# Passing from the expert rows to the attention: first-block gates, queries, keys and values among the last six rows, two weight blocks loaded during the last twelve

**Trace summary.** The page is one execution under the profiler, slowest core; times in us unless marked ns, Lnnn a source line. Parts: engine busy times, 40 slices in busy tenths (PEclk is TensorE's granted clock), DMA queues, the critical chain, the costliest instruction groups (busy, mean ns, idle before and its releaser), DMA issues.

```text
span 3549.5 us, 53022 instructions
## 1 busy us (share of the span) xinstructions
PE 2807.5 (79%) x19100; PEld 1671.1 (47%) x19100; DVE 2222.0 (63%) x5078; ACT 1398.5 (39%) x3589; POOL 851.2 (24%) x780
## 2 busy tenths in 40 slices
PE   4987898788776887786665977777757989999998
PEld 3877344243222433332033822222214889877997
DVE  5854766868777666768835367777775246513276
ACT  1212443434434434443326134444434347523275
POOL 0000443334334333433400033344442000000000
PEclk8988999999888998887676989899878999999999
DMA  8888999999999999999968599999996335432353
GB/s 330 302 313 324 395 420 420 420 420 414 420 420 387 420 413 415 414 413 393 353 253 277 193 420 421 420 414 421 419 416 268 134 115 189 160 116 110 126 188 126
DMA packets 177181, 1152.87 MB, mean 325 GB/s; under 512 B 21892, under 2 KB 30508, under 8 KB 43324
## 3 DMA queue, kind: packets, MB, share of 16 engines
q0 software_dynamic: 111632, 810.60, 55.6%
q1 hardware_dynamic: 59132, 321.70, 24.4%
q10 hardware_dynamic: 6192, 17.67, 1.3%
HBM read 1128.60 MB, written 21.27 MB: 324 GB/s over the span
## 4 chain that ended last, share of the span: by engine, by line
PE 41%; DMA 35%; DVE 10%; issue 6%; ACT 5%; POOL 1%; SPq 1%; ACTq 0%; another core or an unknown queue 0%; DVEq 0%; POOLq 0%
DMA AR<-in_peer_uv,AR 31%; PE PS L2889 11%; PE PS L1306 7%; DVE AR L1494 4%; PE PS L1264 3%; DMA W<-in_ada_w 3%; PE PS L658 3%; PE PS L3387 2%; DVE AR L1469 2%; PE PS L388 2%; PE PS L2058 2%; POOL AR L1518 1%; PE PS L519 1%; PE PS L2692 1%; PE PS L1922 1%
## 5 line engine op out<-in xcount | busy, mean ns | idle before, releaser
L1306 PE MATMUL PS<-AR 64*64 64x512 f32 x6144 | 987.8, 723 | 498.2 <-ACT AR L1380 492.6
L1494 DVE CUSTOM_DVE_ANT_0 AR<-AR,H 128x1024 f32<-128x1024 f32 x768 | 938.8, 1225 | 542.5 <-DMA AR<-in_peer_uv,AR 522.3
L1518 POOL DMA_INDIRECT AR<-in_peer_uv,AR x768 | 846.6, 1102 | 1629.9 <-PE PS L1306 1153.0
L1306 PEld LDWEIGHTS PS<-AR 64*64 64x64 f32 x6144 | 180.7, 148 | 945.4 <-ACT AR L1380 829.6
L1375 ACT ACTIVATE SM<-SM 128x1 f32<-128x1 f32 x768 | 155.5, 202 | 1170.3 <-DVE SM L1494 1160.3
L1264 PE MATMUL PS<-HT,W 128*128 128x256 f32 x1280 | 428.5, 440 | 0.0
L1264 PEld LDWEIGHTS PS<-HT,W 128*128 128x128 f32 x1280 | 217.6, 200 | 426.6 <-issue 414.8
L1380 ACT ACTIVATE AR<-AR,SM 128x64 f32<-128x64 f32 x768 | 267.2, 348 | 25.5 <-PE PS L1306 0.4
L2889 PE MATMUL PS<-XP,WP 128*128 128x256 f32 x2112 | 261.3, 286 | 6.6 <-ACT AR L3063 3.5
L2889 PEld LDWEIGHTS PS<-XP,WP 128*128 128x128 f32 x2112 | 260.2, 195 | 8.9 <-DVE WP L3086 3.8
L1377 ACT ACTIVATE SM<-SM 128x1 f32<-128x1 f32 x768 | 226.2, 295 | 24.9
(11 more groups left out here) (407 smaller groups left out, 3360.0 us busy)
## 6 DMA issues: line engine op xcount, KB each, us to landing
W<-in_ada_w SPq DMA_DIRECT2D x48, 1024.0 KB, 15.9
W<-in_peer_w_q SPq DMA_DIRECT2D x44, 1024.0 KB, 9.5
W<-in_ffn_out SPq DMA_DIRECT2D x22, 1024.0 KB, 4.8
W<-in_ffn_gate SPq DMA_DIRECT2D x20, 1024.0 KB
W<-in_ffn_val SPq DMA_DIRECT2D x20, 1024.0 KB
W<-in_cm_w_in SPq DMA_DIRECT2D x16, 1024.0 KB, 7.9
AR<-min_scr SPq DMA_DIRECT2D x16, 1024.0 KB, 6.6
AR<-in_peer_uv,AR POOLq DMA_INDIRECT x768
```

Of the source, the lines that this page charges most:

```text
L1306: mm = pe.matmul(PS[c * self.HP:(c + 1) * self.HP, 4 + (u % 2) * 2 + half, :], self.DIAG[rows_, r % 4, :], self.UV[rows_, r % RING, D + c ...
L1494: v.tensor_tensor_reduce(rows_, rows_, H[:, self.tb(u), :], 1.0, 0.0, ALU.mult, ALU.add, self.ACTV[:, u % 2, k:k + 1]).then_inc(u_used.sem, 1)
L1518: g.indirect_dma_start(out=self.UV[:, r % RING, :], out_offset=None, in_=t["peer_uv"], in_offset=bass.IndirectOffsetOnAxis(ap=self.IDS[:, ...
```

**Old kernel.**

- time, median of 3 runs: 3545.65 us
- the profiled execution: span: 3549.5 us
- busy: PE: 2807.5 us (79%)
- busy: DVE: 2222.0 us (63%)
- busy: ACT: 1398.5 us (39%)
- DMA, mean over the span: 325 GB/s
- chain that ended last: PE 41%, DMA 35%, DVE 10%
- the last expert row on DVE starts at: 2710.70 us

**Task.**

```python
def _peer(h, w_q, sub_keys, u_tab, v_tab):
    ...
        ue = jnp.take(u_tab, ids, axis=0)
        ve = jnp.take(v_tab, ids, axis=0)
        act = jax.nn.gelu(jnp.einsum("nd,nhkd->nhk", hb, ue).astype(jnp.float32))
        return jnp.einsum("nhk,nhkd->nd", (g * act).astype(hb.dtype), ve)

def first_block(...):
    ...
        x = x + g2 * _peer(_modulate(_rmsnorm(x, norm2_g[i]), sh2, sc2), ...)
    ...
    return _rmsnorm(x, final_g)

# second block: x = x + fox_mixer(rmsnorm(x, fox_norm[layer]), ...)
def fox_mixer(h, w_in, b_f, w_out):
    proj = h @ w_in
    qkv = proj[..., :3 * FOX_WIDTH].reshape(b, s_len, 3, FOX_HEADS, FOX_HEAD_DIM)
    q, k, v = qkv[:, :, 0], qkv[:, :, 1], qkv[:, :, 2]
    logf = jax.nn.log_sigmoid((proj[..., 3 * FOX_WIDTH:] + b_f).astype(jnp.float32))
    cum = jnp.cumsum(logf, axis=1)
    ...
```

**Modification.** Two loads wait for twelve rows less. The work on block 0 for the attention is turned into a generator, and it is taken one step at a time behind each of the last six rows instead of behind the last. The steps of `Ends` for block 0 begin one row earlier and stand closer together; those for block 1 run behind the last row as they did.

```diff
@@ class Ends, act
-                    yield from until("act", self.row0 + 3 * n)
+                    yield from until("act", self.row0 + 2 * n)
...
-                    yield from until("act", self.row0 + 3 * n + 1)
+                    yield from until("act", self.row0 + 2 * n + 1)
...
-                yield from until("act", self.row0 + 8)
+                yield from until("act", self.row0 + 5)
@@ class Ends, dve
-                    yield from until("dve", self.row0 + 3 * n)
+                    yield from until("dve", self.row0 + 2 * n)
...
-                    yield from until("dve", self.row0 + 3 * n + 1)
+                    yield from until("dve", self.row0 + 2 * n + 1)
@@ class Ends, pe
-                yield from until("pe", self.row0 + 7)
+                yield from until("pe", self.row0 + 5)
@@
-        ends = Ends(2 * HEADS * TOPK - TOPK + 5)
+        ends = Ends(2 * HEADS * TOPK - TOPK + 4)
@@ first_pe
-            peer1.pe(ends.pe(0), lambda: drain(norm2d.pe((1,))))
-            first_chunk["fox_rows"]()
+
+            def rows_ahead():
+                yield from ends.pe(0)
+                yield from first_chunk["fox_rows"](ends.row0 + 6)
+
+            peer1.pe(rows_ahead(), lambda: drain(norm2d.pe((1,))))
             drain(ends.pe(1))
@@ fox, sync
-                sp.wait_ge(u_used.sem, peer1.uu + peer1.rows)
+                sp.wait_ge(u_used.sem, peer1.uu + peer1.rows - 12)
                 load(0, uw[0], t["fox_qk"][0])
                 load(2, uw[2], t["fox_v"][0])
+                sp.wait_ge(u_used.sem, peer1.uu + peer1.rows)
                 load(1, uw[1], t["fox_qk"][1])
@@ fox, first_queries and first_values, behind each matmul
+                        yield from until("pe", row0 + (i * KT + k + 1) / 6)
...
+                    yield from until("pe", row0 + (k + 1) / 3)
@@ fox
-            def first_rows():
+            def first_rows(row0):
+                yield from until("pe", row0)
                 pe.wait_ge(n_ht.sem, ht_at - 2)
                 pe.wait_ge(par_in, 32)
                 pe.wait_ge(sums_taken.sem, st)
                 first_gates(0)
-                first_queries(0)
-                first_values(0)
+                yield from until("pe", row0 + 1)
+                yield from first_queries(0, row0 + 1)
+                yield from first_values(0, row0 + 4)
@@ fox, pe_
-                first_queries(1)
+                drain(first_queries(1))
                 cumulate()
-                first_values(1)
+                drain(first_values(1))
```

More of the change, by code:

```diff
@@ L2643, in first_gates, with first_queries @@
                     mm.then_inc(f_sums, 1)
-            def first_queries(tb):
+            def first_queries(tb, row0=0):
                 pe.wait_ge(w_full[0], (uw[0] + 1) * 16)
@@ L2650, in first_queries, with first_values @@
                                        HT[:, k, tb * P:(tb + 1) * P], start=(k == 0), stop=(k == KT - 1))
-                if tb:
-                    mm.then_inc(w_used[0], 1)
-            def first_values(tb):
+                        if tb and i and k == KT - 1:
+                            mm.then_inc(w_used[0], 1)
+                        yield from until("pe", row0 + (i * KT + k + 1) / 6)
+            def first_values(tb, row0=0):
                 pe.wait_ge(w_full[2], (uw[2] + 1) * 16)
@@ L2658, in first_values @@
                                    W[:, 2, k * COLS:(k + 1) * COLS], start=(k == 0), stop=(k == KT - 1))
-                if tb:
-                    mm.then_inc(w_used[2], 1)
+                    if tb and k == KT - 1:
+                        mm.then_inc(w_used[2], 1)
+                    yield from until("pe", row0 + (k + 1) / 3)
             def cumulate():
```

**After the run.** The kernel needs nearly the same time, 0.28% more.

The kernel with the change takes 3552.1 us (median of 10 runs, 3545.93 to 3555.61), the kernel before 3537.08 us (median of 10, 3531.03 to 3546.23). The ratio is 1.0028, 95% interval 1.0016 to 1.0040: slower by 0.28%, which is 9.9 us of 3537.08. (Medians of the kernel before taken beside later runs were 3540.71 and 3543.44 us, so a median of its own wanders by some us. The two medians of ten stand 15.0 us apart, more than the ratio says; its interval is 5.7 to 14.1 us. The ratio is the measure.)

A forecast was written before the change was run, and what follows sets the result against it. It took the kernel as bound by its transfers until the experts' last rows. Its terms, +4.9 - 2.1 + 2.5 + 0.2 = +5.5 us on 3545.65, gave about 3551 us, 8 times in 10 between 3542 and 3557.

The forecast's parts named there:

- likeliest case: Whole kernel: time within 0.2% of the kernel before, chance 0.54.
- The traffic of the two weight blocks: Among the last gathers: 2.1 MB at 422 GB/s, no gap to hide it, last row about 4.9 us later.
- The gain at the turns: Second block's turns, behind the last row: no longer wait behind the values on TensorE, 2.1 us gained.
- The 4.8 us of landing: Behind the last row: the weights' landing goes, but another chain runs there, so only about 2 us can be gained.
- the passes between the rows: Last rows: query and value passes mostly fit behind slower gathers, first block's norm moves earlier; 0.2 us counted.
- a way to a slower end: Rows 252 to 255: passes at half clock delay the last rows 3 us, 3554 us or more; over 0.2% slower, 0.34.
- the clock: Behind the last row: TensorE idles some 8 us, slow stretch falls on second block's queries and values, about 2.5 us.

**Why the prediction was right in its time and wrong in its terms.**

The kernel became slower by 0.28% (1.0016 to 1.0040), about 9.9 us. The main cause is two costs of about 5 us each against a gain of 2 us: two weight blocks loaded among the last gathers, in a stretch with no room for transfers, and a fall of TensorE's clock onto work that sets the end. The work was also brought forward to where TensorE, as it was placed, had no room, while the chain that sets the end behind it, the sum and two norms of the second token block, stayed where it was. In numbers, counted from row 244 of the 256 expert rows to the first projection of the attention's rounds: +4.97 us for the last eleven rows, +1.80 us for a late end of the last row on TensorE, -2.04 us at the turns (transposes) of block 1, the second token block, +5.23 us for TensorE at the half clock; together +9.97 us. These terms are read from one profiled execution of each kernel.

The prediction said 3551 us, within 3542 to 3557, and the median is 3552.1 us. Its likeliest case was a change within 0.2%, from a sum of +5.5 us; the measured 0.28% lies beyond that bound, though its interval reaches down to 0.16%. It had the direction; the sum was too small by 4.4 us, in two of its four terms. That the time came within 1.1 us is luck: the 5.5 us were added to 3545.65 us, the median of the first three runs before, which lies 8.6 us above the median of all ten (3537.08 us). From there the same sum gives 3542.6 us, 9.5 us short of what was measured.

**The traffic of the two weight blocks, said to be 4.9 us, was right: 4.97 us.** With only the two loads moved twelve rows forward and nothing else changed, the rows from 244 to 255 took 32.29 us against 27.32 us; with the loads cut to 8 KB each they took 27.48 us. DMA was busy 1.01 of the time at 422 GB/s before, and 2.1 MB at that rate are 5.0 us. It shows in the trace as two gathers, one behind the other, that take about 5.0 us each instead of 2.48 us (the second comes 4.98 us behind the first): while both queues have work, the gathers get about half. The Trainium skill says in "DMA: Bandwidth & Descriptors", section "Queues, rings and completion order", that each DMA engine takes turns between the queue rows that have work; the trace agrees, by the 4.98 us against 2.48 us.

**The gain at the turns, said to be 2.1 us, was right: 2.04 us.** Before, the turns of block 1 waited behind the values of block 0; now they start 1.34 us, instead of 3.38 us, after VectorE begins H, the normed block 1. But freeing TensorE of block 0's work was not what this needed: with the two loads moved and nothing else, the turns followed after 1.34 us too, because the queries of block 0 ran at full clock (3.82 us instead of 6.56 us). The 2 us before the change were a price of the slow stretch in those queries. The 4.8 us of landing that the change hides were beside the path, as said: with the loads moved and cut to almost nothing and no other part of the change, the whole gained 0.4 us by the trace, and its ratio was 0.9996 (0.9987 to 1.0006).

**The step that failed first is the passes between the rows, put at 0.2 us: they cost 1.80 us.** The prediction let them fit behind gathers that come slower. But the two loads delay the gathers up to row 247, and behind it the rows come about 2.5 us apart again. There TensorE has to do, in order, the turns of block 0 (1.61 us), a row at the half clock (1.92 us), the gate sums (1.99 us), and then for each row 1.02 us and up to 1.54 us of passes, 2.56 us in all. So it falls behind at the turns and gate sums and never catches up, and the last row starts on TensorE 4.04 us behind VectorE instead of 2.23 us. With the same passes put behind the last row it was 2.23 us again. The half clock has a large part in it: at full clock the turns and the row behind them take 1.02 us each (the turns where the two loads were moved, cut to 8 KB each, and nothing else was changed; the row further on in the same chain), 1.5 us less than here. TensorE works without a gap from there to the last row, so an estimate is that only 0.3 us of the 1.80 would remain. No run tried this; but in a run with the same work among the rows and more of it at the half clock the sum was 2.28 us late and not 1.80. The prediction had named the half clock as a way to a slower end, by 3 us, in the passes of rows 252 to 255; those ran at a clock of 1.00, and it was the work ahead of them that ran slowly. And 1.80 us is the price beside delayed gathers; with the loads cut, so that the gathers were on time, the same passes moved the sum from 3.39 us behind the last row to 7.94 us. The loads' 4.97 us and the passes' 4.55 us overlap: taking the loads' traffic out of the whole change won back 2.68 us only.

**The other is the clock, put at 2.5 us: it cost 5.23 us.** That the slow stretch would move onto the second block's work was right. TensorE stood idle from 2716.8 to 2724.2 us, its clock fell in that time from 1.00 to 0.50, that is from 2.4 to 1.2 GHz, and stood there until 2736 us. The size was taken from the first queries alone (6.56 against 3.82 us, 2.7 us). The slow stretch also covered the turns with their copies (0.87 us more) and the gate sums (1.62 us more, 3.59 against 1.96), and the queries gave 2.74 us; the values, which the prediction named, ran at 3.70 us as before. That the 5.23 us are the clock is shown by the run with the passes put behind the last row: there the clock stood at 1.00 from the turns on, and from the turns to the first projection it took 13.62 us, as before. Filling the idle time with work that changes nothing won back 3.55 us of the 5.23. The Trainium skill says in "TensorE: Matmul & The Clock Gate", section "What's actually happening", that the slow state is the default and activity lifts it. The trace of the change agrees: idle for 7.4 us it fell, and at work it came back. But idle time is not all: with the idle time filled the clock still fell, 3.4 us long, amid work on the queries, and with the two loads alone it fell after an idle time of 1.61 us. Before the change there was a slow stretch too, 2716 to 2722 us, but in the first block's queries, in the shadow of the norm of block 1, where it cost only through the turns' wait, 2.04 us.

**What to carry to other kernels.**

Work that is brought forward into a stretch bound by transfers pays its own bytes there at full price, here 5.0 us for 2.1 MB; it pays off only if what it frees is longer on the path, so first look for the chain beside it that sets the end (here sum, norm, norm, turns: 2.04 us could be had in it and not the 4.8 us of the landing). Count the engine that gets the work row by row against the pace of the rows, in order and at the clock granted there; 2.56 us of work every 2.48 us never catches up what a burst ahead of it has lost. And when TensorE's work is moved out of a wait, ask what follows that wait: here it then ran at 1.2 GHz, and a slow stretch that had lain in the shadow came onto the path.

**What the runs showed that was not expected.**

The last gathers do not end with the traffic. In the kernel before DMA moves 418 to 422 GB/s until 2704 us, then only 45 and 29 GB/s from 2706 to 2710, while the rows go on coming 2.48 us apart, the last at 2710.70:

```profile
2702.00:2704.00 2.00, 0.01 (x1) 0.00 (x0) 1.58 (x5) 1.93 (x5) 0.00 (x0) 1.00 1.01 422
2704.00:2706.00 2.00, 1.20 (x8) 0.21 (x8) 1.28 (x3) 1.41 (x5) 0.00 (x0) 0.88 0.66 274
2706.00:2708.00 2.00, 1.97 (x9) 0.36 (x9) 0.98 (x2) 0.85 (x3) 0.00 (x0) 0.50 0.11 45
2708.00:2710.00 2.00, 2.00 (x19) 1.46 (x16) 1.23 (x2) 0.47 (x2) 0.00 (x0) 0.77 0.07 29
```

The DMA share of 0.07 to 0.11 is near one engine of sixteen, so it looks as if one engine were two rows behind the others and set the pace of all. Late issue is not the reason: GpSimd issued the last gather at 2696.91 us. Which engine, and why, was not tried.

The place of the slow stretch is not fixed by the program alone. With the two loads alone, TensorE worked with hardly a pause from 2708.8 to 2717.9 us and the clock stayed at 1.00 there; with the same program and the loads cut, it was at 0.50 from 2706 to 2712 us in the same work. The one had its slow stretch later, which cost 3.30 us from the turns on; the other cost nothing there, and 1.49 us in the wait before the turns (2.83 us against 1.34). What decides between them is open, and part of the difference between single traces may be of this kind.
